# The first layer's modulation by halves of the features, with the low-rank weight slabs between the two halves

**Profile.** The page is one execution under the profiler, slowest core; times in us unless marked ns, Lnnn a source line. Parts: engine busy times, 40 slices in busy tenths (PEclk is TensorE's granted clock), DMA queues, the critical chain, the costliest instruction groups (busy, mean ns, idle before and its releaser), DMA issues.

```text
span 4651.4 us, 66523 instructions; the slowest of 8 cores (4634.0 to 4651.4 us)
## 1 busy us (share of the span) xinstructions
PE 4357.3 (94%) x24116; PEld 2182.3 (47%) x24570; DVE 1861.5 (40%) x3371; ACT 1385.4 (30%) x2701; POOL 513.2 (11%) x765
## 2 busy tenths in 40 slices
PE   0899999998799999999999999999979999999998
PEld 0544444466444444444444444445654444444444
DVE  6543333024565443354653334301274552114543
ACT  0641001276454000112553200115764520002121
POOL 2000000023300000132000000001240000002300
PEclk9999999999999999999999999999999999999999
DMA  9769667333648866614472968733265586223264
GB/s 321 164 153 246 172 172 202 99 120 110 142 154 195 210 186 188 111 37 103 152 160 64 237 169 229 209 102 103 86 170 141 159 215 118 55 59 73 56 172 144
DMA packets 400944, 692.87 MB, mean 149 GB/s; under 512 B 93648, under 2 KB 331504, under 8 KB 356848
## 3 DMA queue, kind: packets, MB, share of 16 engines
q0 software_dynamic: 162000, 272.77, 29.4%
q1 hardware_dynamic: 238624, 415.82, 27.9%
HBM read 667.38 MB, written 159.60 MB: 178 GB/s over the span
## 4 chain that ended last, share of the span: by engine, by line
PE 85%; DVE 4%; DMA 4%; issue 3%; ACT 2%; POOL 1%; DVEq 0%; SPq 0%; ACTq 0%; POOLq 0%
PE PS L793 18%; PE PS L568 16%; PE PS L719 14%; PE PS L593 11%; PE PS L853 9%; PE PS L634 4%; PE PS L761 3%; PE PS L736 3%; PE PS L741 2%; PE PS L547 1%; DMA AR<-ab_w_in 1%; DMA QR<-AR 1%; DMA QN<-AR 1%; DMA A<-w_mod 1%; ACT AR L1027 1%
## 5 line engine op out<-in xcount | busy, mean ns | idle before, releaser
L568 PE MATMUL PS<-AR,A 128*128 128x512 bf16 x4003 | 892.3, 381 | 6.3 <-DVE A L1400 1.3
L793 PE MATMUL PS<-A,AR 128*128 128x512 bf16 x4010 | 881.9, 379 | 4.5
L719 PE MATMUL PS<-AR,A 128*128 128x512 bf16 x3010 | 660.8, 379 | 3.3
L793 PEld LDWEIGHTS PS<-A,AR 128*128 128x128 bf16 x4096 | 400.0, 98 | 480.2
L568 PEld LDWEIGHTS PS<-AR,A 128*128 128x128 bf16 x4096 | 400.2, 98 | 477.4 <-issue 11.0
L1027 ACT ACTIVATE AR<-PS 128x1024 bf16<-128x1024 f32 (+3 forms) x544 | 433.9, 817 | 187.7 <-PE PS L741 90.8
L719 PEld LDWEIGHTS PS<-AR,A 128*128 128x128 bf16 x3072 | 300.3, 98 | 361.6
L853 PE MATMUL PS<-AR,A 128*128 128x512 bf16 x1998 | 457.0, 379 | 2.6
L593 PE MATMUL PS<-A,AR 128*128 128x512 bf16 x2008 | 440.6, 379 | 2.1
L1185 DVE SCALAR_TENSOR_TENSOR AR<-AR,csF 128x2048 f32<-128x2048 f32 x150 | 351.7, 2345 | 171.1 <-DMA AR<-w_mod 168.7
L1418 DVE TENSOR_TENSOR AR<-PS,AR 128x512 bf16<-128x512 f32 x128 | 88.5, 691 | 600.5 <-ACT AR L1044 600.5
(11 more groups left out here) (120 smaller groups left out, 3377.2 us busy)
## 6 DMA issues: line engine op xcount, KB each, us to landing
AR<-w_mod POOLq DMA_DIRECT2D x96, 1024.0 KB, 8.6
AR<-w_mod SPq DMA_DIRECT2D x64, 1024.0 KB, 6.9
AR<-sg_w_in POOLq DMA_DIRECT2D x24, 2048.0 KB, 24.5
AR<-ab_w_in POOLq DMA_DIRECT2D x22, 2048.0 KB, 21.3
A<-w_mod POOLq DMA_DIRECT2D x32, 1024.0 KB, 20.0
AR<-x SPq DMA_DIRECT2D x32, 1024.0 KB, 7.0
XB<-AR SPq DMA_DIRECT2D x32, 1024.0 KB, 5.3
AR<-XB SPq DMA_DIRECT2D x32, 1024.0 KB, 8.3
```

The lines of the kernel that those rows point to most:

```text
L568: ins = e.matmul(bank(b), A3[:, kc, t * 128:(t + 1) * 128], wv[:, kc, :], start=kc == 0, stop=kc == 15)
L719: ins = e.matmul(bank(b), A3[:, kc, t * 128:(t + 1) * 128], wv[:, kc, :], start=kc == 0, stop=kc == 15)
L793: ins = e.matmul(bank(b), wv[:, kc, cb * 128:(cb + 1) * 128], A3[:, kc, tg * 512:(tg + 1) * 512], start=kc == 0, stop=kc == 15)
```

**Timings so far.**

| | before |
|---|---|
| time, two runs | 4656.94 and 4832.23 us, median 4744.58 us |
| the profiled execution's own time | 4652.92 us |
| its span on the slowest core (6); all cores | 4651.4 us; 4634.0 to 4651.4 us |
| granted TensorE clock, dies 0 and 1 | 0.993, 0.993 |
| TensorE busy over the span | 4357.3 us (94%) |
| VectorE, ScalarE, GpSimd busy | 1861.5 us (40%), 1385.4 us (30%), 513.2 us (11%) |
| TensorE busy, 0 to 60, 60 to 100, 100 to 140, 140 to 160 us | 0.00, 6.95, 13.35, 14.24 us |
| DMA, 20 to 60, 60 to 100, 100 to 140, 140 to 160 us | 342, 339, 254, 158 GB/s |
| ScalarE busy, 180 to 200 us | 18.64 of 20 us |
| chain that ended last, 0 to 330 us | products of L634 25.4%, w_in slabs' DMA 14.1%, w_mod's DMA 11.6%, L1185 7.9% |

**Task.**

```python
mod = silu(c) @ w_mod[l] + b_mod[l]                    # (B, 3 * 2048)
shift, scale, gate = jnp.split(mod[:, None, :], 3, axis=-1)
h = rmsnorm(x, g_pre[l]) * (1 + scale) + shift         # needs all of x's row; shift, scale per feature
...
z = h @ w_in                                           # (B, S, 5952), contracts over 2048 features
cq, ckv, kr, ... = jnp.split(z, ...)                   # 512 + 256 + 64 columns come first
q  = rmsnorm(cq,  g_q)  @ w_uq                         # 512 -> 8 heads x 192
kv = rmsnorm(ckv, g_kv) @ w_ukv                        # 256 -> 8 heads x 256
```

**Change tried.** The 32 blocks are divided by features instead of by kind: block k of half j holds scale and shift of features 1024j to 1024j+1023, as two pieces of 1024 columns per row. The slabs q and kv are queued between the halves; ukv and uq are queued later, when the second half has been added and the low-rank transposes of tile 4 are done. Once half 0 is summed, TensorE does the transposes of features 0 to 1023 of tiles 0 to 3 and the first 8 of the 16 matmuls of both products of tiles 0 and 1, whose banks stay held until the other 8 follow. Four of the ring's buffers move out of A, since features 0 to 1023 of A are now written during the second half. x is loaded and scaled earlier for four tiles.

```diff
--- before.py
+++ after.py
@@ -113,6 +113,7 @@
 
 SLAB = slab_plan()
 
+EARLY = 4
 MODS = {-1: [(0, 1), (0, 0)], 0: [(0, 2), (1, 1), (1, 0)], 1: [(1, 2), (2, 1), (2, 0)], 2: [(2, 2), (3, 1), (3, 0)], 3: [(3, 2)]}
 
 FINISHED = [m for stage in range(DEPTH) for m in MODS[stage]]
@@ -380,7 +381,8 @@
 
         def mblock(stage, i):
             if stage < 0:
-                return A[:, 4096 * (i % 7):4096 * (i % 7) + 4096].bitcast(F32)
+                c = (32768, 36864, 40960, 0, 4096, 16384, 20480)[i % 7]
+                return AR[:, c:c + 4096].bitcast(F32)
             return AR[:, 32768 + 4096 * (i % 3):32768 + 4096 * (i % 3) + 4096].bitcast(F32)
 
         def macc(stage):
@@ -537,11 +539,12 @@
                 return 4 * ((turn["fm"] - 1) % 2)
 
 
-            def transposes(n, t):
+            def transposes(n, t, parts=(0, 1)):
                 pe.wait_ge(dve_done, ("h", n, t))
-                for q in range(2):
-                    pe.wait_ge(*banks.put(6 + q, ("tr", n, t, q)))
-                    tp = bank(6 + q).bitcast(BF16)
+                for q in parts:
+                    b = 6 + (t % 2 if n < 0 and t < EARLY else q)
+                    pe.wait_ge(*banks.put(b, ("tr", n, t, q)))
+                    tp = bank(b).bitcast(BF16)
                     for j in range(8):
                         fc = 8 * q + j
                         ins = e.transpose(tp[:, j * 128:(j + 1) * 128], hrow(n, t)[:, fc * 128:(fc + 1) * 128], identb[:])
@@ -604,9 +607,9 @@
 
                 pe.wait_ge(dve_done, "consts")
                 pe.wait_ge(dve_done, ("mk", -1, j, 15))
-                pe.wait_ge(*banks.put(j, ("mcol", j)))
+                pe.wait_ge(*banks.put(4 + j, ("mcol", j)))
                 for c in range(16):
-                    ins = e.matmul(bank(j)[:, c:c + 1], macc(-1)[:, c * 128:(c + 1) * 128], onesf[:, 0:1], start=True, stop=True)
+                    ins = e.matmul(bank(4 + j)[:, c:c + 1], macc(-1)[:, c * 128:(c + 1) * 128], onesf[:, 0:1], start=True, stop=True)
                 ins.then_inc(mm.h, mm.up(("mcol", j)))
 
             def mod_sum(stage, j, b):
@@ -617,21 +620,25 @@
                 pe.wait_ge(*banks.put(b, key))
                 e.matmul(bank(b)[0:64, 0:32], mpart[:], sel[:], start=True, stop=True).then_inc(mm.h, mm.up(key))
 
-            def lowrank_units(l, units):
+            def lowrank_units(l, units, part=None):
                 for t, name in units:
                     pe.wait_ge(act_done, ("hT", l - 1, t))
-                    pe.wait_ge(dve_done, ("hT", l - 1, t))
+                    if part != 0:
+                        pe.wait_ge(dve_done, ("hT", l - 1, t))
                     n = 512 if name == "q" else 384
                     w = (name, l)
                     wv = wview(w, 16, n)
                     key = ("e" + name, l, t)
-                    b = lr()
+                    b = banks.at(key) if part == 1 else lr()
                     pe.wait_ge(w_sema(w), w)
                     if name == "kv":
                         pe.wait_ge(dve_done, ("kvrot", l))
-                    pe.wait_ge(*banks.put(b, key))
-                    for kc in range(16):
+                    if part != 1:
+                        pe.wait_ge(*banks.put(b, key))
+                    for kc in range(16) if part is None else range(8 * part, 8 * part + 8):
                         ins = e.matmul(bank(b)[:, 0:n], A3[:, kc, t * 128:(t + 1) * 128], wv[:, kc, :], start=kc == 0, stop=kc == 15)
+                    if part == 0:
+                        continue
                     ins.then_inc(mm.h, mm.up(key))
                     if t == 15:
                         mm.also(("done", w))
@@ -652,9 +659,9 @@
             def lowrank(l):
                 for t in range(16):
                     if l == 0:
-                        transposes(-1, t)
+                        transposes(-1, t, (1,) if t < EARLY else (0, 1))
                         if t >= 1:
-                            lowrank_units(0, ((t - 1, "q"), (t - 1, "kv")))
+                            lowrank_units(0, ((t - 1, "q"), (t - 1, "kv")), 1 if t - 1 < 2 else None)
                         if t >= 2:
                             lowrank_turn(0, t - 2)
                     else:
@@ -857,9 +864,12 @@
                     if t > 0:
                         spatial(l, t - 1, u % 4)
 
-            for j in range(2):
-                start_sum(j)
+            start_sum(0)
             pe.wait_ge(ld_ident, 0)
+            for t in range(EARLY):
+                transposes(-1, t, (0,))
+            lowrank_units(0, ((0, "q"), (0, "kv"), (1, "q"), (1, "kv")), 0)
+            start_sum(1)
             for l in range(DEPTH):
                 if l % 2 == 0:
                     even_projection(l)
@@ -897,8 +907,8 @@
             def transposed(n, t):
                 key = ("tr", n, t, 0)
                 act.wait_ge(mm, key)
-                act.wait_ge(dve_done, "col0" if n < 0 else ("cols", n + 1))
-                src = bank(6).bitcast(BF16).rearrange("p (c t) -> p c t", t=128)
+                act.wait_ge(dve_done, ("col", 0) if n < 0 else ("cols", n + 1))
+                src = bank(banks.at(key)).bitcast(BF16).rearrange("p (c t) -> p c t", t=128)
                 for kc in range(8):
                     e.activation(out=A3[:, kc, t * 128:(t + 1) * 128], in_=src[:, kc, :], func=AF.Identity,
                                  bias=mc(0)[:, kc:kc + 1], scale=mc(1)[:, kc:kc + 1]
@@ -966,14 +976,16 @@
 
             def even_projection(l):
                 if l == 0:
-                    for t in range(3):
+                    for t in range(EARLY):
                         square_and_root(-1, t)
+                    for t in range(EARLY):
+                        transposed(-1, t)
                     for t in range(17):
-                        if t < 16:
+                        if EARLY <= t < 16:
                             transposed(-1, t)
                         if t >= 1:
                             lowrank_stats(0, t - 1)
-                        if t + 3 < 16:
+                        if EARLY <= t + 3 < 16:
                             square_and_root(-1, t + 3)
                 else:
                     for t in range(16):
@@ -1093,8 +1105,8 @@
             def transposed(n, t):
                 key = ("tr", n, t, 1)
                 dve.wait_ge(mm, key)
-                dve.wait_ge(dve_done, "col0" if n < 0 else ("cols", n + 1))
-                src = bank(7).bitcast(BF16).rearrange("p (c t) -> p c t", t=128)
+                dve.wait_ge(dve_done, ("col", 1) if n < 0 else ("cols", n + 1))
+                src = bank(banks.at(key)).bitcast(BF16).rearrange("p (c t) -> p c t", t=128)
                 for kc in range(8, 16):
                     e.tensor_scalar(A3[:, kc, t * 128:(t + 1) * 128], src[:, kc - 8, :], mc(1)[:, kc:kc + 1],
                                     mc(0)[:, kc:kc + 1], ALU.mult, ALU.add
@@ -1199,19 +1211,20 @@
                     e.tensor_reduce(mpart[:, c * 16:(c + 1) * 16], tmp.rearrange("p (b i) -> p b i", i=32), AX.X, ALU.add
                                     ).then_inc(dve_done.h, dve_done.up(("fold", stage, j, c)))
 
-            def start_scale():
-
-                dve.wait_ge(mm, ("mcol", 0))
-                e.tensor_tensor(mc(1), bank(0)[:, 0:16], first_t[:, 0:16], ALU.add).then_inc(dve_done.h, dve_done.up("scale"))
-                banks.taken(("mcol", 0), dve_done)
-                dve.wait_ge(dve_done, "scale")
-                e.scalar_tensor_tensor(mc(1), mc(1), 1.0, first_t[:, 32:48], ALU.add, ALU.mult
-                                       ).then_inc(dve_done.h, dve_done.up("col1"))
-
-            def start_shift():
-                dve.wait_ge(mm, ("mcol", 1))
-                e.tensor_tensor(mc(0), bank(1)[:, 0:16], first_t[:, 16:32], ALU.add).then_inc(dve_done.h, dve_done.up("col0"))
-                banks.taken(("mcol", 1), dve_done)
+            def start_columns(j):
+
+                key = ("mcol", j)
+                got = bank(banks.at(key))
+                c = slice(8 * j, 8 * j + 8)
+                dve.wait_ge(mm, key)
+                e.tensor_tensor(mc(0)[:, c], got[:, 0:8], first_t[:, 16 + 8 * j:24 + 8 * j], ALU.add
+                                ).then_inc(dve_done.h, dve_done.up(("shift", j)))
+                e.tensor_tensor(mc(1)[:, c], got[:, 8:16], first_t[:, 8 * j:8 * j + 8], ALU.add
+                                ).then_inc(dve_done.h, dve_done.up(("scale", j)))
+                banks.taken(key, dve_done)
+                dve.wait_ge(dve_done, ("scale", j))
+                e.scalar_tensor_tensor(mc(1)[:, c], mc(1)[:, c], 1.0, first_t[:, 32 + 8 * j:40 + 8 * j], ALU.add, ALU.mult
+                                       ).then_inc(dve_done.h, dve_done.up(("col", j)))
 
             def mod_finish(stage, j):
 
@@ -1299,17 +1312,15 @@
 
             def even_projection(l):
                 if l == 0:
-                    start_shift()
```

(35 more changed lines are left out.)

**Effect.** The edit hardly moved the run time (+0.44%).

The changed kernel took 4705.07 us in the median of 44 runs (lowest 4675.55), the one before 4681.11 us in the median of 42 (lowest 4652.20). The ratio is 1.0044, with a 95% interval of 1.0024 to 1.0064: slower by 0.44%, about 20 us, and certainly not faster.

The account below looks back on a forecast made before the run. DMA bounds the first 150 us, then TensorE to 267 us. Against 9 us of costs stood early products (6), half transposes (2) and waits (about 4): some 3 us net, from 4653 to 4657 us to 4651 us, range 4633 to 4671.

Parts of the forecast that it names:

- a stage that ends 3 us earlier: First stage: 9 us of costs against early products, half transposes and saved waits; TensorE leaves some 3 us earlier, net.
- within 2%: Whole kernel: time within 2% of before, chance 0.96; 0.02 each for faster or slower by over 2%.
- What bounds the stretch: First stage: DMA bounds the first 150 us, then TensorE to 267 us at one tile per 7.33 us.
- Behind which transfer the products wait: Kernel before: kv's first product, at 147.71 us, waits behind its slab and not behind the modulation.
- The last block moves from 119 to about 141 us: Modulation: slabs q and kv, 3,328 KB at about 155 GB/s, take 21 us ahead of the last 16 blocks.
- the strongest way to the other side: Modulation: half-length w_mod pieces or a ring-starving slab delay the last block 10 to 15 us more; kernel about 4665 us.
- The loop after the sum: First stage: second halves of the products begin at about 153.5 us; TensorE leaves the stage some 3 us earlier, net.
- Done early (6 us), four half transposes (2 us): Tiles 0 and 1: half their products done early save 6 us; four half transposes save 2 us.
- ukv and uq, queued at about 190 us, should still be there: End of first stage: slabs ukv and uq, queued at about 190 us, should still arrive by 260 us.

**Why the prediction was wrong.**

The forecast was 4651 us, a stage that ends 3 us earlier, and 0.96 for "within 2%". That last part held; the time, 20 us slower, lies outside the range of 4633 to 4671 us, on the other side of before. The main cause: the last block of the modulation lands so late that the sum behind it begins 35.1 us later than before (156.5 for 121.4 us, medians of eight cores). Of these, 26.9 us hang on the slabs q and kv queued ahead of the second half, and 8.2 us on the rows of 4 KB in place of 8 KB. Only 9.9 us have come back when the stage ends. The stage ends 25.2 us later, the bv products begin 22.9 us later, and the rest of the kernel takes 4061.6 us in both.

- **What bounds the stretch: right.** DMA to 150 us, then TensorE at one tile per 7.33 us. The changed kernel keeps that pace (7.34 us).
- **Behind which transfer the products wait: right in kind.** Before, the products waited for slabs and the modulation had slack; now the chain of last step, sum, columns and evictions is bare. With the slab order alone changed in the kernel before, the second sum moved by 26.0 us and the stage's end by 12.7; the rest, 13.3 us, was that slack. So the 9.9 us that came back in the changed kernel don't show that the early products gained anything: without any early work more came back.
- **"The last block moves from 119 to about 141 us": this step failed.** It puts the sum at 143.4 us; it came at 156.5, 13.1 us later. I had given the slabs 21 us by their bytes at 155 GB/s, and the smaller rows nothing. With the slab order alone changed in the kernel before, the sum moved by 26.0 us, and with the whole change except the short rows by 26.9 (148.3 us), 4.9 more than the forecast has. The rows of 4 KB in place of 8 KB make the other 8.2 us of the 13.1. In the kernel before the same rows alone moved the sum by 21.8 us, 11.7 of it already at the first sum; in the changed kernel all 8.2 stand at the first sum, and behind the slabs the short rows cost nothing more. Why, no run here tells. The rate shows a part of that (318 GB/s in the changed kernel for 344 before, from 20 to 60 us on core 0); the landing shows more, 22.5 us from issue for 16.3. I named short rows, or a slab in the middle that starves the ring, as the strongest way to the other side, 10 to 15 us and 4665 us in all. At the sum that size came about (13.1 us), but from two parts, and the ring was not starved: with the slab order alone changed the DMA engines stayed at nine tenths busy or more from 40 to 155 us. Both parts should have been in the sum and not beside it.
- **The loop after the sum: mis-sized.** Forecast from the sum to the stage's end were some 124 us (153.5 less 143.4, 110 for the loop, and about 4 for the turn of the last tiles); it took 137.4. The rows name three terms that I had left out: tiles 0 and 2 at a clock of 0.50 after the wait (at most 5.8 us on core 1; a try to keep it up with extra matmuls didn't reach over the sum, so that is a bound and not a measurement; the kernel before lost 3.9 us in the same way), 3.6 us at tile 2, and the x tiles that meet the held slabs (TensorE waited 1.7 to 6.5 us behind them, by core).
- **The wait at tile 2.** The early products hold all four of their banks over the whole wait, so tile 2 can't start before tile 0 has gone through ScalarE and VectorE. With the early products left out and the slabs behind all blocks, this wait fell from 3.6 to 0.6 us. I counted the early products as 6 us won and the half transposes as 2, and didn't look at whose banks they keep.
- **"Done early (6 us), four half transposes (2 us)": this step failed too.** From the second sum to the end of the stage the changed kernel took 137.4 us, and the kernel with only the slab order changed, which does nothing early, 134.0. Without the wait that holds ukv and uq back it was 129.9, so by estimate the early work wins some 4 us of the 8 (the two kernels differ also in row length and in when x comes), and the hold takes them and more. Up to the first bv product the changed kernel and the one with only the slab order changed take the same 448.6 us from the sum, and the one without the hold 445.0.
- **"ukv and uq, queued at about 190 us, should still be there": right, but not free.** GpSimd holds them until the low-rank transposes of tile 4 are done. They came in time, at the price of x: ScalarE waited up to 7.4 us for a tile. With this hold taken out the stage ended 6.0 us earlier, yet the bv products began only 2.1 us earlier.
- **Which part is to blame.** Neither alone. By the median span of the cores with an undisturbed clock, short rows alone cost 10.9 us, the slab order alone 10.2, both with the early work 19.9. Undoing one of them in the changed kernel leaves 13.6 us (slabs behind all blocks) or 13.3 us (long rows). So the early work doesn't pay for either: with the slab order changed, adding it and the hold took the loss from 10.2 to 13.3 us.

**What to carry to other kernels.**

Moving a transfer ahead delayed everything queued behind it by its full time and more (26 us for an estimated 21), so first write down what stands behind the delayed one: a short serial chain (here step, sum, columns, eviction, 13 us) costs nothing under a longer transfer and everything when it comes last. Don't size a change of row length by GB/s; look at the time from issue to landing, since a ring of buffers advances by whole blocks. Work done early that holds its result banks over a wait takes them from the work after it, so count the banks as well as the microseconds, and run the new order once without the early work: that kernel shows what the early work itself brings.

**What the runs showed of the hardware that was not expected.**

With the row length alone changed, blocks of 1 MB in rows of 4 KB landed 23.3 us after issue, in rows of 8 KB 16.3 us, with the queue kept full and 16.93 and 17.64 MB moved in the same 60 us (core 0). By bytes it is 4%, by whole blocks 3 of 16.

The record of TensorE's granted clock and the pace of its products did not always agree. These are stretches of the trace, core 1 of the changed kernel (busy us and instructions of PE, PEld, DVE, ACT, POOL, then clock, DMA share, GB/s):

```profile
60.00:100.00 40.00, 8.98 (x48) 8.45 (x48) 13.40 (x15) 10.66 (x15) 2.81 (x4) 1.00 1.08 245
100.00:140.00 40.00, 9.64 (x48) 5.04 (x48) 23.77 (x13) 10.67 (x31) 6.33 (x9) 0.70 0.97 312
140.00:160.00 20.00, 2.02 (x10) 2.05 (x10) 14.39 (x7) 0.00 (x0) 0.00 (x0) 0.50 0.43 153
160.00:180.00 20.00, 17.05 (x95) 11.58 (x94) 6.89 (x26) 5.47 (x16) 0.00 (x0) 0.65 0.10 23
```

Here the record is at its lower level, 0.50 of full speed (1.2 of 2.4 GHz), in the 40 us behind the early products. In the kernel before, the engine stood idle for 50.64 us between the two sums, after 6.96 us of float32 matmuls, and the record shows 1.00 all through. Stretches of its core 6, in the same order:

```profile
100.00:121.00 21.00, 0.00 (x0) 0.00 (x0) 18.02 (x11) 0.00 (x0) 6.47 (x7) 1.00 1.01 328
137.00:140.00 3.00, 2.80 (x7) 1.03 (x7) 1.18 (x5) 0.30 (x1) 0.00 (x0) 1.00 1.30 167
147.00:150.00 3.00, 2.29 (x8) 1.11 (x9) 0.49 (x2) 0.00 (x0) 0.00 (x0) 0.50 1.06 151
```

The pace settles which of the two is right. These are the first product of that kernel and two of its weight loads, one before each 128x512 matmul:

```profile
137.20 4.80 PE L634 MATMUL PS<-AR,A 128*128 128x512 bf16 x15 [2.86 <-DMA AR<-ab_w_in]
137.20 0.15 PEld L634 LDWEIGHTS PS<-AR,A 128*128 128x128 bf16 x1 [0.28 <-issue]
137.62 0.15 PEld L634 LDWEIGHTS PS<-AR,A 128*128 128x128 bf16 x1 [0.28 <-issue]
```

and two of the changed kernel, core 1, with the stretch around them:

```profile
168.63 0.15 PEld L639 LDWEIGHTS PS<-AR,A 128*128 128x128 bf16 x1 [0.28 <-issue]
169.06 0.15 PEld L639 LDWEIGHTS PS<-AR,A 128*128 128x128 bf16 x1 [0.28 <-issue]
168.00:171.00 3.00, 2.75 (x7) 1.02 (x8) 2.12 (x9) 0.00 (x0) 0.00 (x0) 0.50 0.00 0
```

Both pairs start 0.42 to 0.43 us apart, the one at a recorded 1.00, the other at 0.50; at full pace 32 matmuls of a tile take 6.22 us, 0.19 us each. So the kernel before ran its first products at the pace of the lower level, and its record came late: it reads 0.50 only from about 147 us. The changed kernel's early products show the same, 0.43 us apart from 106.46 us at a recorded 1.00. The Trainium skill, "TensorE: Matmul & The Clock Gate", section "The HAM clock gate", states that an idle array falls to 1.2 GHz. The record of the changed kernel agrees with it (0.50 in the wait), and so does the pace of the first products in the kernel before, though its record of 1.00 does not. For reading a trace: after a long idle stretch look at the spacing of the weight loads, and not at the recorded clock alone.
